# Sample attention: the compression's first layer in plain fp32 instead of split fp32r, and a second set of selected rows

## The chip, the cores and the metric

One core of a Trainium2 chip runs the kernel. The metric is device microseconds of one execution, the median of several runs. Engines: PE is TensorE (PEld its weight loads), DVE VectorE, ACT ScalarE, POOL GpSimd, SP SyncE.

## The reference

One step of a hybrid decoder layer for a prompt of 1024 tokens and for 8 sample sequences with 4 new tokens each. The change is in the native sparse attention of the samples. Each sequence has 4096 past rows in two paged caches (compressed branch and selected branch). The compressed branch cuts the past rows into chunks of 16, takes a two-layer perceptron over two neighbouring chunks, and attends over the 255 results:

```
ch  = kv.reshape(n_chunks, 16, 2, KV_HEADS, 64)
h_a = einsum('nsckd,csdh->nckh', ch, w1[:, 0]);  h_b = einsum('nsckd,csdh->nckh', ch, w1[:, 1])
hid = gelu(h_a[:-1] + h_b[1:] + c0)
ckv = einsum('nckh,chd->nckd', hid, w2) + b2
```

Its softmax picks 16 blocks of 64 rows of the selected cache; the second branch attends over those, a third over a window of 512 rows, and the three are gated. All arithmetic of the reference is fp32.

## The kernel before

The program is a row of nine stages, each with one instruction list per engine; a stage ends when all engines have drained. The stage at issue is `sample_stage` (L1308 to L1804). It loops over the 8 sequences (b = 0 to 7, "batch" below). The order on each engine is written out by hand, and engines meet through counting semaphores.

A batch has two gathers of 4.19 MB, each in two halves, issued by POOL as indirect DMAs (L1407 to L1420): `xc`, the compressed cache's rows, and `xs`, the selected cache's rows. There is one buffer for each. `xc` of batch b is asked for when the 16 groups of batch b-1 have been turned, `xs` of batch b when the products of batch b-1 that read it are done (`pv_summed`, L1419). POOL's list is in order, so both go out together at the end of a batch's products, `xs` of the next batch first, then `xc` of the batch after it.

The first layer needs the gathered rows transposed. `turn(b, c, ..)` (L1432) makes for c = 0 (keys) and c = 1 (values) eight groups of four 128x128 transposes into PSUM banks 0 to 3. Each group of 128x512 is evicted twice: ACT copies it as fp32r, its high part (`highs`, L1598, instruction L1603), and DVE subtracts that from the group, its low part (`lows`, L1665, instruction L1668). The bank is free when the low part is written (L1437). `w1` is split in the same way once, by ACT (L1595) and DVE (L1660).

`hidden(b, c, part, ..)` (L1445) multiplies: for each of 8 pieces of two parts three fp32r matmuls, high by high, high by low, low by high (L1456, L1457), 512 columns in part 0 and 510 in part 1. It waits until all eight low parts of its c are there (L1446).

PE's list for batch b: `hidden(b, 1, 0)`, `fold_out(b-1)`, `hidden(b, 1, 1)`, `keys_values(b, 0)`, `keys_scores(b)` (36 transposes of `xs` and of the window, L1493, copied by ACT in L1621, and the scores, L1478), `keys_values(b, 1)` (L1472), the compressed scores (L1533), `turn(b+1, 0)`, the transposes of the probabilities (L1537), half of `hidden(b+1, 0, 0)`, sums (L1543), the other half, a small matmul, `hidden(b+1, 0, 1)`, the spread mask (L1556), half of `turn(b+1, 1)`, two small transposes (L1561, L1563), the other half, the transposed probabilities (L1571) and the products with the values (L1583 to L1589). DVE's list puts `lows(b+1, 0)` around the softmax of the compressed scores and `lows(b+1, 1)` behind `nb`, the row maxima that L1563 has turned (L1790 to L1792). ACT's list has `highs(b+1, 0)` and `highs(b+1, 1)` after the exponential of the compressed scores, ahead of the exponentials of the selected scores. So the seven rounds b = 0 to 6 prepare the next batch; before them stands a start-up that turns and multiplies batch 0.

`k.buf` places tiles in one SBUF arena; `kT` (the turned selected keys) shares the place of the high parts of c = 0.

Of the kernel before, what the change touches and what calls it, by code (L numbers as in the profile page):

```python
# [27 lines left out]
ACT = mybir.ActivationFunctionType  # L28
# [42 lines left out]
MASKW = SEQ + WINDOW + P + PCMP + 1  # L71
COMPRESSED = 32 * 512 + 64 * P
SPLIT = 9 * KD * DE + 4 * D + 4 * DE


class Kernel:


    def __init__(self, nc, ctx):
# [25 lines left out]
        self.compressed = {}  # L105
        for n, tensors in enumerate(((("c_x_high", 16 * 512, F32R), ("c_x_low", 16 * 512, F32R),
                                      ("c_w1_high", 32 * P, F32R), ("c_w1_low", 32 * P, F32R)),
                                     (("below_w1", 32 * 512 + 32 * P, F32), ("c_w1_raw", 32 * P, F32)))):
            with ExitStack() as places:
                for name, words, dtype in tensors:  # L110
                    self.compressed[name] = places.enter_context(nc.sbuf_tensor(name, [P, words], dtype))
        slots = [(m, u) for m in range(3) for u in range(2)]
# [1195 lines left out]
def sample_stage(k, d, stash, ident):  # L1308
# [6 lines left out]
    SELW, ALLW = 2 * 512 + NNEW, 2 * 512 + P + 2 * NNEW  # L1315
    A = k.compressed
    base = k.low
    w1_raw, w1_high, w1_low = (shaped(A[n][:, :], (2, 16, P)) for n in ("c_w1_raw", "c_w1_high", "c_w1_low"))
    x_high, x_low = (shaped(A[n][:, :], (2, 8, KVH * CN)) for n in ("c_x_high", "c_x_low"))
    kT = k.buf(KVH * CN * 8)  # L1320
    k.low = base + COMPRESSED
    xc, xs, xw = k.buf(2, CHW), k.buf(2, CHW), k.buf(4, KVW)
    w2, b1, pe_in = k.buf(2, HD), k.buf(2), k.buf(2, 16)
# [18 lines left out]
    chunk_ready = sem("chunk_ready")  # L1342
    xc_loaded, xs_loaded = k.own_sem("s_xc_loaded"), k.own_sem("s_xs_loaded")
    small_loaded, dve_step = sem("small_loaded"), sem("step")
    stored = [sem(f"stored{u}") for u in (0, 1)]
    c0_summed, c0_ready, w1_ready, w1_split = sem("c0_summed"), sem("c0_ready"), sem("w1_high"), sem("w1_split")
    turned, high_copied, low_copied = sem("chunks_turned"), sem("chunks_high"), sem("chunks_low")
    hid_summed, cubed, sig_ready, hid_ready = sem("hid_summed"), sem("cubed"), sem("sigmoid"), sem("hid_ready")
# [13 lines left out]
    def sync(sp):  # L1362
        for to, src in ((w1_raw, d["cmp_w1"].rearrange("p (c j n) -> p c j n", c=2, j=16)),
                        (w2, d["cmp_w2"].rearrange("p (c n) -> p c n", c=2)), (b1, d["cmp_b1"]),
                        (pe_in, d["pe"].rearrange("p (c j) -> p c j", c=2)), (b2k, d["cmp_b2k"]),
                        (b2v, d["cmp_b2v"].partition_broadcast(P).rearrange("p o n -> p (o n)"))):
            sp.dma_start(to, src).then_inc(params_loaded, 16)
# [27 lines left out]
    def gpsimd(pool):  # L1395
# [18 lines left out]
        gather(0, xc, xc_loaded, "cache_cmp")  # L1414
        gather(0, xs, xs_loaded, "cache_slc")
        for b in range(1, NSEQ):
            pool.wait_ge(turned, 16 * b)
            gather(b, xc, xc_loaded, "cache_cmp")
            pool.wait_ge(pv_summed, b)  # L1419
            gather(b, xs, xs_loaded, "cache_slc")  # L1420

    pages_loaded = k.own_sem("s_pages_loaded")

    def tensor(pe):
        pe.wait_ge(params_loaded, 96)
        for c in range(2):
            for j in range(16):
                ins = nc.tensor.matmul(ps[:, 7, c:c + 1], w1_raw[:, c, j], pe_in[:, c, j:j + 1],
                                       start=(j == 0), stop=(j == 15))
        ins.then_inc(c0_summed, 1)  # L1430

        def turn(b, c, pieces):  # L1432
            pe.wait_ge(xc_loaded, 32 * b + 32)
            for s2 in pieces:
                n = 16 * b + 8 * c + s2
                if n >= 4:
                    pe.wait_ge(low_copied, n - 3)  # L1437
                for h in range(KVH):
                    for half in range(2):
                        at = ((c * KVH + h) * CSTR + 2 * s2) * HD  # L1440
                        to = ps[:, s2 % 4].rearrange("p (n h) -> p h n", h=KVH)[:, h, half * P:(half + 1) * P]
                        ins = nc.tensor.transpose(to, xc[:, half, at:at + P], ident)  # L1442
                ins.then_inc(turned, 1)

        def hidden(b, c, part, pieces=range(8)):  # L1445
            pe.wait_ge(low_copied, 16 * b + 8 * c + 8)  # L1446
            if part == 0 and pieces[0] == 0 and b:
                if c == 0:
                    pe.wait_ge(win_read, b)
                else:  # L1450
                    pe.wait_ge(imp_ready, b)
            n = KVH * (CN - part)
            for s2 in pieces:
                m = part * 8 + s2
                ins = None
                for a, v in ((w1_high, x_high), (w1_high, x_low), (w1_low, x_high)):  # L1456
                    ins = nc.tensor.matmul(ps[:, 4 + c, 0:n], a[:, c, m], v[:, c, s2, KVH * part:KVH * part + n],  # L1457
                                           start=(m == 0 and a is w1_high and v is x_high),
                                           stop=(m == 15 and a is w1_low))
            if part == 1:  # L1460
                ins.then_inc(hid_summed, 1)
# [20 lines left out]
        def keys_scores(b):  # L1482
            pe.wait_ge(xs_loaded, 32 * b + 32)
            pe.wait_ge(q_ready, b + 1)
# [26 lines left out]

        pe.wait_ge(w1_split, 1)
        turn(0, 0, range(8))
# [3 lines left out]
        for b in range(NSEQ):  # L1517
# [46 lines left out]
            if more:  # L1564
                turn(b + 1, 1, range(4, 8))
                pe.wait_ge(low_copied, 16 * (b + 1) + 16)
            for half in range(2):
# [10 lines left out]
            pe.wait_ge(act_pT, b + 1)  # L1578
            pe.wait_ge(dve_pT, b + 1)
            for n in range(8):  # L1580
                for j in range(J):
# [10 lines left out]
    def scalar(act):  # L1592
        act.wait_ge(params_loaded, 96)
        for c in range(2):
            nc.scalar.activation(w1_high[:, c].rearrange("p j n -> p (j n)"),  # L1595
                                 w1_raw[:, c].rearrange("p j n -> p (j n)"), ACT.Copy).then_inc(w1_ready, 1)

        def highs(b, c, pieces):  # L1598
            if b:
                act.wait_ge(hid_summed, 2 * b - 1 + c)  # L1600
            for s2 in pieces:
                act.wait_ge(turned, 16 * b + 8 * c + s2 + 1)
                nc.scalar.activation(x_high[:, c, s2], ps[:, s2 % 4], ACT.Copy).then_inc(high_copied, 1)  # L1603

# [4 lines left out]

        highs(0, 0, range(8))  # L1610
        highs(0, 1, range(8))
        sigmoid(0, 0)
        for b in range(NSEQ):
# [17 lines left out]
            if more:  # L1631
                highs(b + 1, 0, range(8))
                highs(b + 1, 1, range(8))
            act.wait_ge(nb_ready, b + 1)
# [13 lines left out]
    def vector(dve):  # L1648
# [8 lines left out]
        dve.wait_ge(c0_ready, 1)  # L1657
        for c in range(2):
            dve.wait_ge(w1_ready, c + 1)
            ins = nc.vector.tensor_tensor(w1_low[:, c].rearrange("p j n -> p (j n)"),  # L1660
                                          w1_raw[:, c].rearrange("p j n -> p (j n)"),
                                          w1_high[:, c].rearrange("p j n -> p (j n)").bitcast(F32), ALU.subtract)
        ins.then_inc(w1_split, 1)

        def lows(b, c, pieces):  # L1665
            for s2 in pieces:
                dve.wait_ge(high_copied, 16 * b + 8 * c + s2 + 1)
                nc.vector.tensor_tensor(x_low[:, c, s2], ps[:, s2 % 4], x_high[:, c, s2].bitcast(F32), ALU.subtract  # L1668
                                        ).then_inc(low_copied, 1)

        def cube(b, c):
# [37 lines left out]

        lows(0, 0, range(8))  # L1710
        lows(0, 1, range(8))
        cube(0, 0)
        gelu(0, 0)
        for b in range(NSEQ):
# [26 lines left out]
            nc.vector.tensor_scalar(st[:, 1:2], st[:, 0:1], -ATT_SCALE, None, ALU.mult).then_inc(cmp_max, 1)  # L1741
            if more:
                lows(b + 1, 0, range(2))
# [4 lines left out]
            if more:  # L1748
                lows(b + 1, 0, range(2, 8))
            dve.wait_ge(cmp_turned, b + 1)  # L1750
# [39 lines left out]
            nc.vector.tensor_copy(nb, ps[:, 6, 0:2]).then_inc(nb_ready, 1)  # L1790
            if more:
                lows(b + 1, 1, range(8))  # L1792
            dve.wait_ge(probs_turned, 3 * b + 2)
# [1441 lines left out]
```

## Time and profile before

| | |
|---|---|
| median of 3 runs (lowest, highest) | 2823.49 us (2822.08, 2826.85) |
| the profiled execution | 2820.2 us |
| its span, first to last instruction | 2818.4 us |
| mean granted TensorE clock | 0.885 of full speed |
| sample stage, by the first parameter load and the last store's end | about 984.7 to 1545.3 us |

The page gives each engine's busy time, the span in 40 slices, the DMA queues, the chain of work that ended last, and groups of instructions. The chain of waits can also be listed in order of time; the timeline lists instructions; a table by stretch gives busy time, granted clock and DMA load between two times. A matmul's own duration overlaps the next one, so its price in a stream is the distance from start to start.

### The profile page before, as it was taken

To read this page: it belongs to the slowest core of one execution; us is meant where nothing else is said; L and a number is where in the kernel's file an instruction comes from. 1 tells how busy PE (TensorE), PEld (TensorE's weight loads), DVE (VectorE), ACT (ScalarE), POOL (GpSimd) and SP (SyncE) were. 2 spreads that over 40 slices of the span, in tenths; PEclk is the share of its full clock that TensorE was granted. 3 is DMA by queue.
4 is the path that set the end of the run, shared out by engine and by line. 5 is a ranking of instruction groups with operands and counts; after the bars stand their busy time and mean duration, and the time that the engine had idled before them with its cause. 6 is when DMAs were issued, how large, how long until landed. Compare 5 with 4: busy or idle time off the path is not lost.

```text
span 2818.4 us, 34190 instructions
## 1 busy us (share of the span) xinstructions
PE 2326.8 (83%) x12790; PEld 1822.4 (65%) x12790; DVE 1400.5 (50%) x2176; ACT 995.1 (35%) x1265; POOL 235.8 (8%) x193
## 2 busy tenths in 40 slices
PE   8999999958988878888886088898962999999980
PEld 8999999954434365656654087554531888888870
DVE  4311233124555434444443765242342999999974
ACT  3111111112222323332332512211421877777762
POOL 0000000001121100000000200100002111111102
PEclk9999999958998979999897567799975999999995
DMA  4232333350000053333332301542215999999957
GB/s 158 112 127 75 111 120 128 111 158 27 8 5 8 12 217 128 127 128 128 128 128 81 112 12 58 150 163 83 89 62 201 412 412 415 414 414 411 413 235 283
DMA packets 109189, 462.59 MB, mean 164 GB/s; under 512 B 21088, under 2 KB 53904, under 8 KB 91208
## 3 DMA queue, kind: packets, MB, share of 16 engines
q1 hardware_dynamic: 73544, 321.77, 29.9%
q0 software_dynamic: 12448, 93.35, 8.1%
q10 hardware_dynamic: 23104, 46.20, 4.4%
q8 instruction: 63, 1.03, 0.1%
q14 instruction: 30, 0.25, 0.0%
HBM read 389.11 MB, written 79.05 MB: 166 GB/s over the span
## 4 chain that ended last, share of the span: by engine, by line
PE 69%; DVE 11%; DMA 9%; issue 5%; ACT 3%; POOL 1%; SPq 1%; ACTq 1%; DVEq 0%; POOLq 0%; PEldq 0%
PE ps L252 11%; PE ps L254 11%; PE ps L253 11%; PE ps L2398 4%; PE ps L1457 4%; PE ps L2323 4%; PE ps L1958 3%; DMA arena<-in_cache_slc,arena 3%; PE ps L1105 2%; PE ps L1087 2%; DVE c_x_low L1668 1%; DMA arena<-in_rope 1%; PE ps L2816 1%; PE ps L1493 1%; PE ps L1583 1%
## 5 line engine op out<-in xcount | busy, mean ns | idle before, releaser
L2948 DVE TENSOR_TENSOR e_low<-e_raw,e_high 128x2048 fp32r<-128x2048 f32 x192 | 430.5, 2283 | 55.7 <-ACT e_high L2886 55.7
L2886 ACT ACTIVATE e_high<-e_raw 128x2048 fp32r<-128x2048 f32 x192 | 356.7, 1912 | 18.9 <-ACT arena L2905 18.9
L252 PE MATMUL ps<-e_high,e_x_high 128*128 128x512 f32 x512 | 203.2, 397 | 10.1 <-DVE e_low L2948 7.5
L254 PE MATMUL ps<-e_high,e_x_low 128*128 128x512 f32 x512 | 200.9, 392 | 0.0
L253 PE MATMUL ps<-e_low,e_x_high 128*128 128x512 f32 x512 | 200.5, 392 | 0.0
L252 PE MATMUL ps<-h_high,wc_high 128*128 128x352 f32 x576 | 187.8, 326 | 1.3 <-ACTq L610 1.3
L253 PE MATMUL ps<-h_low,wc_high 128*128 128x352 f32 x576 | 186.2, 323 | 0.0
L254 PE MATMUL ps<-h_high,wc_low 128*128 128x352 f32 x576 | 185.9, 323 | 0.0
L252 PE MATMUL ps<-w_high,h_high 128*128 128x256 f32 (+1 forms) x576 | 174.0, 302 | 7.8 <-DVE w_low L436 4.9
L254 PE MATMUL ps<-w_high,h_low 128*128 128x256 f32 (+1 forms) x576 | 173.0, 300 | 0.0
L253 PE MATMUL ps<-w_low,h_high 128*128 128x256 f32 (+1 forms) x576 | 172.9, 300 | 0.0
L1169 ACT ACTIVATE arena<-ps 128x1024 f32<-128x1024 f32 x74 | 75.7, 1025 | 255.4 <-PE ps L1090 141.4
L1958 PE MATMUL ps<-arena 128*128 (+1 forms) x512 | 77.8, 304 | 90.4 <-DVE arena L2042 90.4
L1958 PEld LDWEIGHTS ps<-arena 128*128 128x128 f32 x512 | 77.8, 246 | 90.8 <-issue 90.8
L2398 PE MATMUL ps<-arena 128*128 128x512 f32 x288 | 128.6, 601 | 3.1 <-POOL arena L2213 3.1
L2323 PE MATMUL ps<-arena 128*128 128x352 f32 x384 | 122.7, 481 | 7.6 <-DVE arena L2517 6.4
L1603 ACT ACTIVATE c_x_high<-ps 128x512 fp32r<-128x512 f32 x128 | 70.6, 593 | 155.1 <-PE ps L1442 154.7
L1457 PE MATMUL ps<-c_x_high,c_w_high 128*128 128x512 f32 (+1 forms) x256 | 109.2, 427 | 13.6 <-DVE c_x_low L1668 13.6
L252 PEld LDWEIGHTS ps<-e_high,e_x_high 128*128 128x128 f32 x512 | 97.3, 190 | 29.9 <-issue 10.7
L252 PEld LDWEIGHTS ps<-w_high,h_high 128*128 128x128 f32 x576 | 111.0, 193 | 8.3 <-issue 8.3
L621 ACT ACTIVATE arena<-ps 128x352 f32<-128x352 f32 x72 | 33.5, 465 | 230.8 <-PE ps L254 230.8
L253 PEld LDWEIGHTS ps<-w_low,h_high 128*128 128x128 f32 x576 | 111.3, 193 | 0.0
(530 smaller groups left out, 4759.6 us busy)
## 6 DMA issues: line engine op xcount, KB each, us to landing
e_raw<-in_w_gate SPq DMA_DIRECT2D x32, 2048.0 KB, 10.0
e_raw<-in_w_up SPq DMA_DIRECT2D x32, 2048.0 KB, 9.5
e_raw<-in_w_down SPq DMA_DIRECT2D x32, 2048.0 KB, 10.5
scratch_yb<-arena ACTq DMA_DIRECT2D x32, 512.0 KB, 11.2
scratch_zT<-arena ACTq DMA_DIRECT2D x24, 528.0 KB, 2.7
wc_raw<-in_w_cols SPq DMA_DIRECT2D x24, 512.0 KB, 5.4
arena<-in_x_all SPq DMA_DIRECT2D x18, 512.0 KB, 3.5
scratch_yb<-arena SPq DMA_DIRECT2D x16, 512.0 KB, 5.5
```

Of the source, the lines that this page charges most:

```text
L252: nc.tensor.matmul(out, ah, bh, start=start, stop=False)
L253: nc.tensor.matmul(out, ah, bl, start=False, stop=False)
L254: return nc.tensor.matmul(out, al, bh, start=False, stop=stop)
L1087: nc.tensor.matmul(out, key[a][r, b * P:(b + 1) * P], qr[q][r, i % 2], start=(m == 0), stop=False)
L1169: nc.scalar.activation(prob[:, s % NP].rearrange("p a n -> p (a n)"), ps[:, bank:bank + 2].rearrange("p a n -> p (a n)"), ACT.Exp, scale=A ...
L1457: ins = nc.tensor.matmul(ps[:, 4 + c, 0:n], a[:, c, m], v[:, c, s2, KVH * part:KVH * part + n], start=(m == 0 and a is w1_high and v is x_ ...
L1603: nc.scalar.activation(x_high[:, c, s2], ps[:, s2 % 4], ACT.Copy).then_inc(high_copied, 1)
L1958: ins = nc.tensor.matmul(ps[:, u, h * P + SUB * n:h * P + SUB * (n + 1)], kh[:, u, h, n], qh[:, h, bass.ds(i * P + SUB * n, SUB)], start=T ...
L2323: ins = nc.tensor.matmul(ps[:, 2 * (n % 2) + s, 0:W3], w[:, s, c, b * P:(b + 1) * P], oT[:, s, c, g * W3:(g + 1) * W3], start=(c == 0), st ...
L2398: ins = nc.tensor.matmul(ps[:, 4 + 2 * u + half], mg[:, u, c], wo[:, c, half * 512:(half + 1) * 512], start=(c == 0), stop=(c == KD - 1))
L2886: nc.scalar.activation(high[m][:, c], raw[m][u][:, c], ACT.Copy).then_inc(high_ready[m], 1)
L2948: nc.vector.tensor_tensor(low[m][u][:, c], raw[m][u][:, c], high[m][:, c].bitcast(F32), ALU.subtract).then_inc(split_ready[m], 1)
```

## The change

The high and low parts go. ACT copies each turned group once, as fp32 (`copies`); `lows`, the split of `w1` and their semaphores are gone; `hidden` makes one fp32 matmul per piece where there were three fp32r ones. The place that is saved holds a second set of `xs`, chosen by `b % 2`, each with its own semaphore. `xs` of batch 1 is asked for right behind that of batch 0; from batch 2 on `xs` of batch b is asked for once the products of batch b-2 are done, ahead of `xc` of batch b, so a batch earlier than before. The order of the calls in the lists of PE and ACT stays; from DVE's the `lows` are taken out. The rest of the diff renames semaphores (`low_copied` to `copied`) and picks `xs = xs_pair[:, b % 2]` where it is read.

```diff
-    w1_raw, w1_high, w1_low = (shaped(A[n][:, :], (2, 16, P)) for n in ("c_w1_raw", "c_w1_high", "c_w1_low"))
-    x_high, x_low = (shaped(A[n][:, :], (2, 8, KVH * CN)) for n in ("c_x_high", "c_x_low"))
-    kT = k.buf(KVH * CN * 8)
-    k.low = base + COMPRESSED
-    xc, xs, xw = k.buf(2, CHW), k.buf(2, CHW), k.buf(4, KVW)
+    turned_x = k.buf(2, 8, KVH * CN)
+    kT = turned_x[:, 0].rearrange("p s n -> p (s n)")
+    w1 = k.buf(2, 16, P)
+    xc, xs_pair, xw = k.buf(2, CHW), k.buf(2, 2, CHW), k.buf(4, KVW)
...
         gather(0, xc, xc_loaded, "cache_cmp")
-        gather(0, xs, xs_loaded, "cache_slc")
+        gather(0, xs_pair[:, 0], xs_loaded[0], "cache_slc")
         for b in range(1, NSEQ):
+            if b >= 2:
+                pool.wait_ge(pv_summed, b - 1)
+            gather(b, xs_pair[:, b % 2], xs_loaded[b % 2], "cache_slc")
             pool.wait_ge(turned, 16 * b)
             gather(b, xc, xc_loaded, "cache_cmp")
-            pool.wait_ge(pv_summed, b)
-            gather(b, xs, xs_loaded, "cache_slc")
...
-                for a, v in ((w1_high, x_high), (w1_high, x_low), (w1_low, x_high)):
-                    ins = nc.tensor.matmul(ps[:, 4 + c, 0:n], a[:, c, m], v[:, c, s2, KVH * part:KVH * part + n],
-                                           start=(m == 0 and a is w1_high and v is x_high),
-                                           stop=(m == 15 and a is w1_low))
+                ins = nc.tensor.matmul(ps[:, 4 + c, 0:n], w1[:, c, m], turned_x[:, c, s2, KVH * part:KVH * part + n],
+                                       start=(m == 0), stop=(m == 15))
...
-        pe.wait_ge(w1_split, 1)
         turn(0, 0, range(8))
...
-        for c in range(2):
-            nc.scalar.activation(w1_high[:, c].rearrange("p j n -> p (j n)"),
-                                 w1_raw[:, c].rearrange("p j n -> p (j n)"), ACT.Copy).then_inc(w1_ready, 1)
...
-                nc.scalar.activation(x_high[:, c, s2], ps[:, s2 % 4], ACT.Copy).then_inc(high_copied, 1)
+                nc.scalar.activation(turned_x[:, c, s2], ps[:, s2 % 4], ACT.Copy).then_inc(copied, 1)
...
-        def lows(b, c, pieces):
-            for s2 in pieces:
-                dve.wait_ge(high_copied, 16 * b + 8 * c + s2 + 1)
-                nc.vector.tensor_tensor(x_low[:, c, s2], ps[:, s2 % 4], x_high[:, c, s2].bitcast(F32), ALU.subtract
-                                        ).then_inc(low_copied, 1)
```

## Rows read from the trace of the kernel before

**Rows 1.** The page's chain of work that ended last, by engine.
```profile
PE 69%; DVE 11%; DMA 9%; issue 5%; ACT 3%; POOL 1%; SPq 1%; ACTq 1%; DVEq 0%; POOLq 0%; PEldq 0%
```
**Rows 2.** Chain of waits, batch 2 and round 2: start us, us, what.
```profile
1162.46 0.34 PE ps L1589 x2
...
1164.31 15.30 DMA arena<-in_cache_slc,arena
...
1179.65 5.38 PE ps L1493 x24
...
1194.21 0.49 ACT c_x_high L1603
...
1196.62 3.60 DVE c_x_low L1668 x6
...
1224.47 2.72 PE ps L1583 x64
```
**Rows 3.** The waits, sample stage: who waited for whom, us in total, times, longest.
```profile
PE ps L1493 <- DMA arena<-in_cache_slc,arena: 16.2, 6, 4.2
```
**Rows 4.** By stretch, L1493 to L1472, batches 2 to 7: bounds, length, busy, PEclk, DMA, GB/s.
```profile
1179.65:1189.74 10.09, 9.21 (x76) 7.26 (x76) 0.69 (x1) 6.25 (x12) 0.00 (x0) 0.73 0.70 297
1244.09:1254.39 10.30, 9.42 (x76) 7.27 (x76) 0.69 (x1) 6.24 (x12) 0.00 (x0) 0.71 0.81 344
1308.52:1316.75 8.23, 6.70 (x79) 4.88 (x77) 2.34 (x4) 5.84 (x12) 0.00 (x0) 1.00 0.98 419
1373.12:1382.15 9.03, 8.15 (x77) 6.37 (x77) 0.69 (x1) 5.96 (x12) 0.00 (x0) 0.82 0.87 372
1440.05:1449.16 9.11, 8.23 (x76) 6.29 (x76) 0.70 (x1) 6.03 (x12) 0.00 (x0) 0.81 0.77 328
1505.24:1514.47 9.23, 8.35 (x77) 6.57 (x77) 0.69 (x1) 6.31 (x12) 0.00 (x0) 0.82 0.00 0
```
**Rows 5.** Timeline, hidden of batch 2: second and last matmul of each part of 24.
```profile
1163.05 0.39 PE L1457 MATMUL ps<-c_x_low,c_w_high 128*128 128x512 f32 x1
...
1168.07 0.39 PE L1457 MATMUL ps<-c_x_high,c_w_low 128*128 128x512 f32 x1
...
1169.28 0.40 PE L1457 MATMUL ps<-c_x_low,c_w_high 128*128 128x510 f32 x1
...
1174.44 0.39 PE L1457 MATMUL ps<-c_x_high,c_w_low 128*128 128x510 f32 x1
```
**Rows 6.** Eight plain fp32 matmuls of the merge stage (L2398): in the chain, and by stretch.
```profile
1955.29 6.87 PE ps L2398 x16
...
1955.29:1962.16 6.87, 6.87 (x19) 3.04 (x18) 0.69 (x1) 2.37 (x3) 0.00 (x0) 1.00 0.17 66
```
**Rows 7.** Timeline, PE in round 0: late transposes and products.
```profile
1087.52 2.36 PE L1442 MATMUL ps<-arena 128*128 128x128 f32 x16 [1.14 <-DVE c_x_low L1668]
...
1094.41 3.64 PE L1583 MATMUL ps<-arena 128*32 128x128 f32 x64 [0.84 <-DVE arena L1797]
```
**Rows 8.** Timeline, the start-up.
```profile
1012.70 6.22 PE L1442 MATMUL ps<-arena 128*128 128x128 f32 x32 [4.78 <-DVE c_w_low L1660]
...
1017.89 2.71 DVE L1668 TENSOR_TENSOR c_x_low<-ps,c_x_high 128x512 fp32r<-128x512 f32 x4 [0.16 <-ACT c_x_high L1603]
1018.08 1.57 ACT L1603 ACTIVATE c_x_high<-ps 128x512 fp32r<-128x512 f32 x3 [0.22 <-PE ps L1442]
...
1032.50 4.46 ACT L1603 ACTIVATE c_x_high<-ps 128x512 fp32r<-128x512 f32 x8 [12.84 <-PE ps L1442]
1033.13 4.87 DVE L1668 TENSOR_TENSOR c_x_low<-ps,c_x_high 128x512 fp32r<-128x512 f32 x8 [12.53 <-ACT c_x_high L1603]
```
**Rows 9.** DMA: GB/s from 1155 to 1225 us in 40 slices of 1.75 us; a start-up stretch.
```profile
GB/s 0 0 9 0 0 321 290 253 346 431 440 432 442 423 423 414 432 330 133 10 0 0 0 0 5 9 0 0 0 0 0 0 0 0 5 0 0 0 0 0
...
1018.00:1036.00 18.00, 16.17 (x88) 13.04 (x87) 5.34 (x9) 5.07 (x10) 0.00 (x0) 1.00 0.00 0
```
**Rows 10.** Chain of waits, batch 4: the first part of hidden where no gather was waited for.
```profile
1294.33 7.29 PE ps L1457 x24
```

More of the change, by code:

```diff
@@ L71 @@
 MASKW = SEQ + WINDOW + P + PCMP + 1
-COMPRESSED = 32 * 512 + 64 * P
 SPLIT = 9 * KD * DE + 4 * D + 4 * DE
@@ L104, in __init__ @@
                     self.projected[name] = places.enter_context(nc.sbuf_tensor(name, [P, words], dtype))
[L105 to L111, printed above, removed]
         slots = [(m, u) for m in range(3) for u in range(2)]
@@ L1315, in sample_stage @@
     SELW, ALLW = 2 * 512 + NNEW, 2 * 512 + P + 2 * NNEW
-    A = k.compressed
-    base = k.low
-    w1_raw, w1_high, w1_low = (shaped(A[n][:, :], (2, 16, P)) for n in ("c_w1_raw", "c_w1_high", "c_w1_low"))
-    x_high, x_low = (shaped(A[n][:, :], (2, 8, KVH * CN)) for n in ("c_x_high", "c_x_low"))
-    kT = k.buf(KVH * CN * 8)
-    k.low = base + COMPRESSED
-    xc, xs, xw = k.buf(2, CHW), k.buf(2, CHW), k.buf(4, KVW)
+    turned_x = k.buf(2, 8, KVH * CN)
+    kT = turned_x[:, 0].rearrange("p s n -> p (s n)")
+    w1 = k.buf(2, 16, P)
+    xc, xs_pair, xw = k.buf(2, CHW), k.buf(2, 2, CHW), k.buf(4, KVW)
     w2, b1, pe_in = k.buf(2, HD), k.buf(2), k.buf(2, 16)
@@ L1342, in sample_stage @@
     chunk_ready = sem("chunk_ready")
-    xc_loaded, xs_loaded = k.own_sem("s_xc_loaded"), k.own_sem("s_xs_loaded")
+    xc_loaded, xs_loaded = k.own_sem("s_xc_loaded"), [k.own_sem(f"s_xs_loaded{u}") for u in range(2)]
     small_loaded, dve_step = sem("small_loaded"), sem("step")
     stored = [sem(f"stored{u}") for u in (0, 1)]
-    c0_summed, c0_ready, w1_ready, w1_split = sem("c0_summed"), sem("c0_ready"), sem("w1_high"), sem("w1_split")
-    turned, high_copied, low_copied = sem("chunks_turned"), sem("chunks_high"), sem("chunks_low")
+    c0_summed, c0_ready = sem("c0_summed"), sem("c0_ready")
+    turned, copied = sem("chunks_turned"), sem("chunks_copied")
     hid_summed, cubed, sig_ready, hid_ready = sem("hid_summed"), sem("cubed"), sem("sigmoid"), sem("hid_ready")
@@ L1362, in sync @@
     def sync(sp):
-        for to, src in ((w1_raw, d["cmp_w1"].rearrange("p (c j n) -> p c j n", c=2, j=16)),
+        for to, src in ((w1, d["cmp_w1"].rearrange("p (c j n) -> p c j n", c=2, j=16)),
                         (w2, d["cmp_w2"].rearrange("p (c n) -> p c n", c=2)), (b1, d["cmp_b1"]),
@@ L1427, in tensor @@
             for j in range(16):
-                ins = nc.tensor.matmul(ps[:, 7, c:c + 1], w1_raw[:, c, j], pe_in[:, c, j:j + 1],
+                ins = nc.tensor.matmul(ps[:, 7, c:c + 1], w1[:, c, j], pe_in[:, c, j:j + 1],
                                        start=(j == 0), stop=(j == 15))
@@ L1436, in turn @@
                 if n >= 4:
-                    pe.wait_ge(low_copied, n - 3)
+                    pe.wait_ge(copied, n - 3)
                 for h in range(KVH):
@@ L1445, in hidden @@
         def hidden(b, c, part, pieces=range(8)):
-            pe.wait_ge(low_copied, 16 * b + 8 * c + 8)
+            pe.wait_ge(copied, 16 * b + 8 * c + 8)
             if part == 0 and pieces[0] == 0 and b:
@@ L1454, in hidden @@
                 m = part * 8 + s2
-                ins = None
-                for a, v in ((w1_high, x_high), (w1_high, x_low), (w1_low, x_high)):
-                    ins = nc.tensor.matmul(ps[:, 4 + c, 0:n], a[:, c, m], v[:, c, s2, KVH * part:KVH * part + n],
-                                           start=(m == 0 and a is w1_high and v is x_high),
-                                           stop=(m == 15 and a is w1_low))
+                ins = nc.tensor.matmul(ps[:, 4 + c, 0:n], w1[:, c, m], turned_x[:, c, s2, KVH * part:KVH * part + n],
+                                       start=(m == 0), stop=(m == 15))
             if part == 1:
@@ L1482, in keys_scores @@
         def keys_scores(b):
-            pe.wait_ge(xs_loaded, 32 * b + 32)
+            xs = xs_pair[:, b % 2]
+            pe.wait_ge(xs_loaded[b % 2], 32 * (b // 2) + 32)
             pe.wait_ge(q_ready, b + 1)
@@ L1565, in tensor @@
                 turn(b + 1, 1, range(4, 8))
-                pe.wait_ge(low_copied, 16 * (b + 1) + 16)
+                pe.wait_ge(copied, 16 * (b + 1) + 16)
             for half in range(2):
@@ L1579, in tensor @@
             pe.wait_ge(dve_pT, b + 1)
+            xs = xs_pair[:, b % 2]
             for n in range(8):
@@ L1592, in scalar, with copies @@
     def scalar(act):
-        act.wait_ge(params_loaded, 96)
-        for c in range(2):
-            nc.scalar.activation(w1_high[:, c].rearrange("p j n -> p (j n)"),
-                                 w1_raw[:, c].rearrange("p j n -> p (j n)"), ACT.Copy).then_inc(w1_ready, 1)
-        def highs(b, c, pieces):
+        def copies(b, c, pieces):
             if b:
@@ L1608, in sigmoid @@
                                  ).then_inc(sig_ready, 1)
-        highs(0, 0, range(8))
-        highs(0, 1, range(8))
+        copies(0, 0, range(8))
+        copies(0, 1, range(8))
         sigmoid(0, 0)
@@ L1631, in scalar @@
             if more:
-                highs(b + 1, 0, range(8))
-                highs(b + 1, 1, range(8))
+                copies(b + 1, 0, range(8))
+                copies(b + 1, 1, range(8))
             act.wait_ge(nb_ready, b + 1)
@@ L1657, in vector @@
         dve.wait_ge(c0_ready, 1)
[L1658 to L1663, printed above, removed]
-        def lows(b, c, pieces):
-            for s2 in pieces:
-                dve.wait_ge(high_copied, 16 * b + 8 * c + s2 + 1)
-                nc.vector.tensor_tensor(x_low[:, c, s2], ps[:, s2 % 4], x_high[:, c, s2].bitcast(F32), ALU.subtract
-                                        ).then_inc(low_copied, 1)
         def cube(b, c):
@@ L1708, in final @@
             ins.then_inc(out_ready, 1)
-        lows(0, 0, range(8))
-        lows(0, 1, range(8))
         cube(0, 0)
@@ L1741, in vector @@
             nc.vector.tensor_scalar(st[:, 1:2], st[:, 0:1], -ATT_SCALE, None, ALU.mult).then_inc(cmp_max, 1)
-            if more:
-                lows(b + 1, 0, range(2))
             dve.wait_ge(cmp_exp, b + 1)
@@ L1747, in vector @@
             nc.vector.tensor_scalar(p[:, 0:SCMP], p[:, 0:SCMP], st[:, 2:3], None, ALU.mult).then_inc(cmp_probs, 1)
-            if more:
-                lows(b + 1, 0, range(2, 8))
             dve.wait_ge(cmp_turned, b + 1)
@@ L1790, in vector @@
             nc.vector.tensor_copy(nb, ps[:, 6, 0:2]).then_inc(nb_ready, 1)
-            if more:
-                lows(b + 1, 1, range(8))
             dve.wait_ge(probs_turned, 3 * b + 2)
```

## The prediction

> **What bounds the kernel now.** I read the page's chain first: PE carries 69% of the span and DMA 9% [rows 1], so what PE does in its stream is paid in full, and what it waits for is worth looking at one wait at a time. Then the chain of waits of the sample stage in order of time. One batch of it shows three waits the change touches [rows 2]. The products of a round end at 1162.80 (1162.46 + 0.34); then both gathers start, and the transposes of the selected keys (L1493) begin only at 1179.65, with the landing of the first. Later DVE writes low parts until 1200.22 (1196.62 + 3.60), and hidden starts behind that. The gather looks like 15.30 us, but PE is not idle for it: it runs 48 matmuls of hidden meanwhile. So I went to the table of waits: PE stood before L1493 for that gather 16.2 us in all batches together, six times, 4.2 us at most [rows 3]. That, and not 15 us per batch, is what a second set of rows can give back directly. The reader should see there that a long piece of the chain is no measure of what removing it is worth.
>
> **The change part by part.** Terms are against the profiled execution, 2820.2 us (span 2818.4), which lies 3.3 us under the median of 2823.49; I apply the sum to the median.
>
> *Three fp32r matmuls become one fp32 matmul.* In a stream the 512-column matmuls start 228.2 ns apart ((1168.07 - 1163.05) / 22) and the 510-column ones 234.5 ns ((1174.44 - 1169.28) / 22) [rows 5], so a piece costs 684.6 or 703.5 ns. The same shape in plain fp32 stands in the merge stage: eight matmuls are sixteen instructions in 6.87 us at a granted clock of 1.00, 429.4 ns each [rows 6]. A piece becomes 2 x 429.4 = 858.8 ns, at 510 columns in proportion 855.4. That is 174.2 and 151.9 ns more; 8 batches x 2 c x 8 pieces make 128 of each: 22.3 + 19.4 = **+41.7 us**, all in PE's stream and so all on the path. Bounds: nothing in the trace runs this form faster than 429.4, so +41.7 is also the lower end; upper, since 858.8 is 3.8 times 228.2: if a piece takes full four times what an fp32r matmul takes on these very tiles, 912.8 and 938.0 ns, or 17.5 us on top. I take the lower end, since rows 6 has the same instruction, type and width; only the source tile differs.
>
> *The wait for the selected rows.* The gather for the next batch now goes out in the POOL slot where that of the same batch went, a whole round (some 64 us) before it is read: **-16.2 us** [rows 3].
>
> *The clock behind that wait.* From the first L1493 to the end of the scores takes 8.23 us where PE had not stood (clock 1.00) and 10.09, 10.30, 9.03, 9.11 and 9.23 us in five others, with the granted clock between 0.71 and 0.82, so partly at 1.2 instead of 2.4 GHz [rows 4]. The excess is 1.86 + 2.07 + 0.80 + 0.88 + 1.00 = **-6.6 us**. Between 0 (it falls anyhow) and 6.6; I take all of it, because the one batch of rows 4 without the wait had none. At 8.23 us ACT's copies set the pace (5.84 us busy), so nothing more comes from there.
>
> *Low parts of c = 0, rounds 0 to 6.* DVE's six low parts end at 1200.22. ACT's first copy ends at 1194.70 [rows 2] and the next follow 0.55 us apart ((4.46 - 0.60) / 7, taking the first of the eight at 0.60) [rows 8]; the eighth ends at 1198.56, and PE can keep that pace. hidden starts 1.66 us earlier, seven times: **-11.6 us**. DVE's softmax of the compressed scores, which had two low parts ahead of it, comes earlier too but is covered by the copies.
>
> *Low parts of c = 1.* Here DVE wrote none before `nb`, so the second half of the turning stood 1.14 us with ACT's copies done [rows 7]. That wait goes; the last copies and the exponentials of the selected scores behind them on ACT move by as much: 7 x 1.14 = **-8.0 us**. What is late next there is ACT itself.
>
> *Start-up.* PE waited 4.78 us for the split of w1 [rows 8]. What is late next is the first gather of `xc`, asked for just before; both gathers of that time move 8.4 MB, so I allow it 0.3 us: -4.5 us (bounds 0 and -4.8). hidden waits for the last ACT copy in place of the last low part: 1020.60 - 1019.65 and 1038.00 - 1036.96, -0.95 and -1.04. Together **-6.5 us**.
>
> *What I cost at nothing.* ACT's copies cost as much in fp32 as in fp32r and are as many. The freed DVE time is covered elsewhere: what is left of it on the path stands above. On POOL each round issues the same four halves in the same order at the same time; the gather moved past the wait for `turned` and past `xc`, but that wait had long been met there. Two new issues at the start put 4.19 MB behind batch 0's rows, into a stretch in which DMA moved nothing for 18 us [rows 9]; without that gap they would cost the next `xc` some 10 us (at 420 GB/s). SP's queue keeps its list; its 512 KB window load meets the same gathers as before.
>
> Sum: 41.7 - 16.2 - 6.6 - 11.6 - 8.0 - 6.5 = **-7.2 us**, 2816.3 us on the median.
>
> **One rule of the Trainium skill against the rows.** Rows 6 shows a plain fp32 matmul as two instructions of 429.4 ns. The Trainium skill, page "FP8 and Floating Point Precision", section "TensorE Precision Notes", says that true fp32 takes four passes through the array. Read as a rule, four passes stand where the split made three, a third more: by the 228.2 and 234.5 ns of rows 5 the first term would be 59 us instead of 41.7. The count agrees with rows 6, but a pass there takes 214.7 ns, less than rows 5 have, so the measured row decides for the sum.
>
> **The rivals.**
>
> *Slower: the passes keep their pace.* Place: hidden, 256 pieces. If the stream is held by reading the moving tile, an fp32 piece costs four fp32r matmuls of rows 5 and not 3.8, and 17.5 us come on top: +10.3 us, 2833.8. It decides from 7.2 / 512 = 14 ns per instruction on; slower by what can be told from 25 ns on (12.8 us). For it: rows 5 is 6% above the pace of rows 6, on tiles that stay in use, and the 510-column part, which begins two columns in, is slower still. Against it: rows 6 is a measured stream of the same form. Chance 0.07.
>
> *The freed time meets another wait.* The second transfer, `xc` of the next batch, still follows `xs` in the queue: the burst ends at about 1188.5, in slice 19 of rows 9, 26 us after the products. PE will want it, by the terms above, at about 1189 (hidden 2.6 us longer, then 8.23 for the keys, then about 2.8 to the turning). That is a tie, with some 1 us of slack because ACT is busy with the exponential when the turning starts. If it lands late, or the clock falls behind hidden as before, up to the 6.6 us of rows 4 is not won: -0.6 us, 2822.9. For it: the tie. Against it: two transfers, unchanged, had landed within 26 us. Chance 0.15.
>
> *More is won: the clock at the end of a round.* The 64 products took 3.64 us in one round and 2.72 in another [rows 7, 2], and the first part of hidden behind such a round 7.29 us [rows 10] against 24 x 0.228 = 5.5. Both excesses are 0.9 + 1.8 = 2.7 us a round. The standing of 1.14 us ahead of it [rows 7] goes, and hidden fills PE for longer. If half of 7 x 2.7 = 19 us goes, the sum is -16.6, 2806.9; all of it, 2797. Against it: the wait for the exponentials right before the products stays. Chance 0.18.
>
> *It does not do what it says*: the rows still come late. They are asked for one round ahead of use and needed 26 us for both transfers, so I give this 0.01; it would leave +15.6 (7.2 us of gain lose 16.2 and 6.6), 2839.
>
> **How the numbers follow.** The forecast itself has 0.59. Its own spread, from the clock term (0 to 6.6), the start-up (0 to 4.8) and some 5 us of pace, is about 5 us either way, 2811 to 2822. A measurement of this kernel can tell about 0.2%, 5.6 us, from no change. Of the 0.59, 0.41 lie beyond that and 0.18 within. Faster: 0.41 + 0.18 = 0.59. Same: 0.18 + 0.15 = 0.33. Slower: 0.07 + 0.01 = 0.08. The range is 2803 to 2825: down to the half of the third rival and a little more, up over the second; what it leaves out is the first rival and the far end of the third.
>
> **What would show it.** In the changed profile: L1493 without a DMA wait; L1493 to L1472 near 8.2 us at clock 1.00 in every batch; 512 hidden instructions 429 ns apart, 6.9 us a part; turning's second half with no wait for DVE; hidden of c = 0 starting 1.7 us sooner after the exponential; the start-up's first turning near 1008 us. I would be wrong if hidden's instructions stand 440 ns or more apart, if `turn` waits for `xc`, or if the clock falls elsewhere in the round.

## The result and the profile after

The changed kernel took 2796.19 us (median of 4 runs, 2790.09 to 2804.97) beside 2825.17 us before (4 runs, 2822.08 to 2834.69): a ratio of 0.9894 [0.9858, 0.993]. A second measurement gave 2791.42 beside 2827.02 us, 0.9863 [0.9829, 0.9897]. The forecast was 2816.3 us, 7.2 us won, with a range down to 2803; some 29 to 36 us were won.

The two lines of the page that answer to [rows 1]: engines' busy time, and the chain by engine.

```profile
PE 2343.3 (84%) x12534; PEld 1760.2 (63%) x12534; DVE 1319.3 (47%) x2046; ACT 983.6 (35%) x1263; POOL 233.9 (8%) x193
...
PE 73%; DVE 9%; DMA 7%; ACT 5%; issue 2%; POOL 1%; SPq 1%; ACTq 1%; DVEq 0%; POOLq 0%; PEldq 0%
```

PE's share of the chain rises from 69 to 73%, those of DVE and DMA fall: the kernel waits less and multiplies more. The chain of waits of batch 2, in order of time, answers to [rows 2]:

```profile
1155.46 8.90 PE ps L1445 x16
1164.37 0.56 PE ps L1498 x2
1164.92 7.04 PE ps L1445 x16
1171.96 0.60 PE ps L1455 x4
1172.56 0.60 PE ps L1481 x4
...
1185.18 3.82 ACT arena L1586 x8
1189.01 0.04 issue
1189.05 3.70 PE ps L1445 x8
...
1214.22 3.36 PE ps L1571 x64
```

`hidden` (now L1445) runs into the selected keys (now L1481) with no gather between them. Behind the softmax of the compressed scores eight copies by ACT follow each other 0.48 us apart (3.82 / 8), and the next `hidden` starts behind the last one; no DVE write stands there. But the first part of `hidden` took 8.90 us where the second took 7.04, and the products (now L1571) still 3.36. The same stretches by window (length, busy time of PE, PEld, DVE, ACT, POOL, granted clock, DMA share, GB/s):

```profile
1155.46:1164.37 8.91, 8.91 (x18) 3.69 (x18) 1.37 (x7) 0.00 (x0) 3.75 (x4) 0.79 0.89 348
1164.92:1171.96 7.04, 7.04 (x19) 2.96 (x20) 1.20 (x6) 0.00 (x0) 0.00 (x0) 1.00 1.01 433
1172.56:1180.78 8.22, 6.69 (x77) 4.87 (x77) 2.27 (x4) 5.90 (x12) 0.00 (x0) 1.00 0.65 276
```

The third line answers to [rows 4]: the keys to the end of their scores take 8.22 us at a clock of 1.00, and so in all seven batches. The 0.79 of the first line, behind the products, is a mean of the two levels: part of that `hidden` ran at 0.50, the rest at 1.00. The waits of PE in the sample stage, for [rows 3, 7]:

```profile
PE ps L1558 <- ACT arena L1622: 15.7, 8, 2.0
...
PE ps L1445 <- ACT arena L1586: 8.5, 9, 1.0
...
PE ps L1432 <- DMA arena<-in_cache_cmp,arena: 1.9, 3, 1.3
```

No wait for `in_cache_slc` is left, and none of a matmul for a low part. What stayed is the wait for the exponentials ahead of L1558, 2.0 us in each of the seven rounds.

**A ruler.** Everything outside the sample stage is the same code, yet the rest of the span lay between 2260.7 and 2275.7 us over the profiled executions of this study. So I also compare the stage by itself, from its first parameter load to the end of its last products: 553.7 and 555.9 us in two profiles of the kernel before, 529.4 and 526.1 in two of the changed one, 24 to 30 us less. Two profiles of one kernel differ by 2 and 3 us there; the stage of every other kernel below is from one profile, so differences of that size between them show nothing.

### The profile page after: what moved, and what is told of

Its sections match the earlier page's. It is cut to its first block, busy times and chain, and to the rows that moved or that the text cites. A ratio compares the mean times of both kernels' runs of the same rounds, so it can differ in the third digit from the quotient of the medians.

```text
span 2803.0 us, 33542 instructions
## 1 busy us (share of the span) xinstructions
PE 2343.3 (84%) x12534; PEld 1760.2 (63%) x12534; DVE 1319.3 (47%) x2046; ACT 983.6 (35%) x1263; POOL 233.9 (8%) x193
## 4 chain that ended last, share of the span: by engine, by line
PE 73%; DVE 9%; DMA 7%; ACT 5%; issue 2%; POOL 1%; SPq 1%; ACTq 1%; DVEq 0%; POOLq 0%; PEldq 0%
PE ps L244 11%; PE ps L246 11%; PE ps L245 11%; PE ps L1445 8%; PE ps L2360 5%; PE ps L2285 4%; PE ps L1920 3%; PE ps L1097 2%; PE ps L1079 2%; ACT arena L1586 2%; DMA arena<-in_cache_cmp,arena 1%; DMA arena<-in_rope 1%; PE ps L2778 1%; PE ps L1571 1%; DVE arena L1968 1%
## 5 line engine op out<-in xcount | busy, mean ns | idle before, releaser
L1445 PE MATMUL ps<-arena 128*128 128x510 f32 (+1 forms) x512 | 233.0, 607 | 8.5 <-ACT arena L1586 8.5
L1445 PEld LDWEIGHTS ps<-arena 128*128 128x128 f32 x512 | 95.7, 193 | 122.4 <-issue 111.3
L1920 PEld LDWEIGHTS ps<-arena 128*128 128x128 f32 x512 | 79.7, 251 | 91.7 <-issue 91.7
L1586 ACT ACTIVATE arena<-ps 128x512 f32<-128x512 f32 x128 | 64.7, 594 | 177.3 <-PE ps L1432 177.3
L244 PEld LDWEIGHTS ps<-e_high,e_x_high 128*128 128x128 f32 x512 | 97.5, 191 | 30.0 <-issue 10.7
## 6 DMA issues: line engine op xcount, KB each, us to landing
e_raw<-in_w_gate SPq DMA_DIRECT2D x32, 2048.0 KB, 10.2
scratch_yb<-arena ACTq DMA_DIRECT2D x32, 512.0 KB, 10.7
```

Source lines behind the costliest of these rows:

```text
L244: nc.tensor.matmul(out, ah, bh, start=start, stop=False)
L1445: ins = nc.tensor.matmul(ps[:, 4 + c, 0:n], w1[:, c, m], turned_x[:, c, s2, KVH * part:KVH * part + n], start=(m == 0), stop=(m == 15))
L1586: nc.scalar.activation(turned_x[:, c, s2], ps[:, s2 % 4], ACT.Copy).then_inc(copied, 1)
L1920: ins = nc.tensor.matmul(ps[:, u, h * P + SUB * n:h * P + SUB * (n + 1)], kh[:, u, h, n], qh[:, h, bass.ds(i * P + SUB * n, SUB)], start=T ...
```

## The experiments

All kernels and what they gave (us is the median; the ratio is to the kernel before on the same chip, and a row without a ratio is one execution):

| kernel | first layer | low parts written | sets | stage us | us | ratio |
|---|---|---|---|---|---|---|
| before | split | yes | 1 | 553.7, 555.9 | | 1 |
| fp32_alone | fp32 | yes, unread | 1 | 564.0 | 2834.74 | 1.0038 [1.0018, 1.0059] |
| with_lows | fp32 | yes, unread | 2 | 553.6 | 2822.04 | 0.9981 [0.9964, 0.9999] |
| fp32_one_set | fp32 | no | 1 | 533.5 | 2807.07 | 0.9934 [0.991, 0.9958] |
| the change | fp32 | no | 2 | 529.4, 526.1 | 2791.42 | 0.9863 [0.9829, 0.9897] |
| three_fp32r | high parts, thrice | no | 2 | 502.9 | 2769.14 | 0.9781 [0.9748, 0.9813] |
| three_fp32r_xc_first | the same | no | 2 | 495.9 | 2773.39 | |
| before_filler | split | yes | 1 | 537.0 | 2812.66 | 0.9962 [0.9945, 0.9978] |
| filler | fp32 | no | 2 | 515.4 | 2788.23 | 0.989 [0.9841, 0.9939] |
| moved_only | fp32 | no | 2 | 509.2 | 2780.45 | |
| work_moved | fp32 | no | 2 | 502.8 | 2776.4 | 0.9838 [0.9793, 0.9882] |

**The two kernels again** (`after_again`, `before_again`). No edit.

> The changed kernel itself, for a second trace. Theory A (the terms of the sum, mis-sized, and a clock that falls less often): 2788 to 2805 us, about 1.0% under the kernel before; the time of an execution follows the granted clock, and in the sample stage (535 us where the first trace had 537) the rows of hidden, of the copies and of L1493 to L1472 repeat; what differs between the two traces is how many rounds end at the low clock. Theory B (a lucky draw of the clock in the whole program): nearer to 2816, under half a per cent faster.

> The kernel before, for a second trace. If the first trace is typical, its sample stage lasts about 554 us again, with some 90 us at the low clock between its first and its last round. If the changed kernel's gain comes partly from the clock, this trace has again several rounds in which hidden or the keys begin at the low clock, in other rounds than the first; if the first trace was an odd one, its stage is 10 us shorter.

They gave the second figures above: the changed kernel within the range of theory A, the stage of the kernel before at 555.9 us, typical, and a spread of 2 to 3 us for one kernel's stage.

**One part at a time.** From the kernel before to the changed one in three steps. `fp32_alone` multiplies in fp32 but still has DVE write a low part of every group, which PE waits for, and keeps one set of rows and the old order of the gathers; `with_lows` adds the second set; the change takes the low parts out. `fp32_one_set` takes the other way round.

```diff
+                nc.vector.tensor_tensor(dead[:, s2 % 4], ps[:, s2 % 4], turned_x[:, c, s2], ALU.subtract).then_inc(copied, 1)
...
-    xc, xs_pair, xw = k.buf(2, CHW), k.buf(2, 2, CHW), k.buf(4, KVW)
+    xc, xs, xw = k.buf(2, CHW), k.buf(2, CHW), k.buf(4, KVW)
```

The first line alone against the changed kernel is `with_lows`, the last two with the old order of gathers `fp32_one_set`, both together `fp32_alone`.

> The fp32 half of the change alone: one set of selected rows, gathers in the old order. Theory A: hidden lasts 2.6 us longer behind each round's gather and covers most of the 16 us of waiting by itself, so L1493 waits only some 4 us in all; with +41 for hidden, about -25 for the low parts and -7.5 at the start-up it lands 5 to 15 us under the kernel before. Rival, each term of my sum by itself: the waiting stays 16 us, the clock behind it 6.6 us, and the kernel is 5 to 16 us slower than before.

> The changed kernel with DVE's low parts put back as dead work: each group is subtracted into a scratch tile, and hidden and turn wait for it as before. Theory A (two waits of 2.2 and 1.45 us per round, and some 2.5 us at the start-up): 25 to 30 us slower than the changed kernel. My sum's sizes (1.66 and 1.14 us and 2.0): 20 to 22 us slower. If low parts were covered by the clock or by the gathers: under 10.

> The first layer of the compression in fp32 alone: DVE still writes a low part of every piece, into a tile that nothing reads, PE still waits for it, there is one set of selected rows and their gather goes out where it did before. Theory (terms are not additive: a longer hidden covers the gather's landing and keeps PE in work, so the swap costs far less than its 41.7 us): sample stage of some 560 us against 554 to 556 before, 5 to 13 us slower than before in all, the wait at the selected keys 3 to 5 us in seven rounds in place of 15 to 16. Rival (the terms as I summed them, each by itself): stage of some 595 us, 35 to 42 us slower, the wait at the keys still above 12 us.

The swap to fp32, by its terms +41.7 us less 4.5 for the split of `w1`, cost the stage 8 to 10 us (and 0.38% of the time, 10.7 us). The second set gave 10.4 us on top of it, or 4 to 7 without low parts. Taking the low parts out gave 24 to 28 us (30.5 with one set). The theories of `with_lows` and `fp32_alone` came out near what they said. In `fp32_one_set` the wait did (3.6 us), the time did not: some 19 us under the kernel before where 5 to 15 were expected. PE's wait for the selected rows in `fp32_alone`, and below it in `fp32_one_set`:

```profile
PE ps L1480 <- DMA arena<-in_cache_slc,arena: 3.5, 4, 1.4
```

```profile
PE ps L1479 <- DMA arena<-in_cache_slc,arena: 3.6, 4, 1.1
```

The longer `hidden` hides most of the gather by itself: 16.2 us [rows 3] become 3.5 with one set. And the clock behind that wait is back already; three of the seven batches of `fp32_alone`, keys to end of scores, for [rows 4]:

```profile
1113.84:1122.04 8.20, 6.69 (x77) 4.87 (x77) 1.35 (x2) 5.82 (x12) 0.00 (x0) 1.00 0.89 378
1181.43:1189.65 8.22, 6.69 (x78) 4.87 (x76) 2.34 (x4) 5.82 (x12) 0.00 (x0) 1.00 0.70 296
...
1379.99:1388.19 8.20, 6.69 (x76) 4.88 (x77) 1.48 (x3) 5.81 (x12) 0.00 (x0) 1.00 0.88 376
```

So the parts are not worth the same in any order. Summed over the rounds from the timeline of PE, in us (the first row over seven rounds, the others over eight; `after_again` for the change):

| PE's stretch | before | fp32_alone | with_lows | the change |
|---|---|---|---|---|
| `hidden(b, 1, ..)` and the fold | 91.8 | 106.5 | 102.6 | 102.6 |
| small products, wait for the selected rows | 21.4 | 8.6 | 4.8 | 4.8 |
| keys to end of scores | 72.3 | 65.7 | 65.8 | 65.8 |
| `turn(b+1, 0)` to the sums | 84.0 | 90.5 | 88.7 | 72.4 |
| sums to spread | 73.5 | 86.7 | 86.7 | 86.7 |
| spread to transposed probabilities | 65.7 | 65.0 | 65.0 | 54.8 |
| products | 37.0 | 35.9 | 34.6 | 35.8 |

The first row should have grown by 7 x 2.61 = 18.3 us (151.9 + 174.2 ns for each of eight pieces); it grew by 10.8 to `with_lows`, since `hidden` no longer started at a low clock there. Of the 27 to 29 us by which the swap fell short of its terms, the first three rows show 23: 12.8 of the wait, 6.6 behind it and 3.6 (18.3 less 14.7) in `hidden`.

**What fp32 costs now.** Three fp32r matmuls on the high parts only, in place of the fp32 one; the low parts' share of the first layer is left out. `three_fp32r_xc_first` also asks for the chunks ahead of the selected rows.

```diff
+                for r in range(3):
+                    ins = nc.tensor.matmul(ps[:, 4 + c, 0:n], w1_high[:, c, m],
+                                           turned_x[:, c, s2, KVH * part:KVH * part + n],
```

> Two sets, no low parts, but each piece as three fp32r matmuls, all three on the high parts (the low parts' share of the products is left out). Against the changed kernel it shows the price of fp32 alone. If PE's stream is all that counts: 41 us less than the changed kernel. Theory A, with the gather of the compressed rows as the next bound: PE reaches turn 2.6 us earlier in every round, the rows land no sooner, so L1432 waits for the DMA about 2.5 us in seven rounds and only 20 to 32 us are won.

> Three fp32r matmuls of the high parts, two sets, no low parts (the low parts' share left out), and now the compressed rows ahead of the selected ones in POOL's list. If the wait of L1432's counterpart for the compressed rows was what ate half of the price of fp32, that wait goes (11 us in the trace) and the kernel comes out about 2758 us, 33 to 41 us under the changed one; if something else ate it, it stays at 2769.

The first was 22 us faster than the changed kernel, not 41.7, as theory A had it. A wait took the place, in `three_fp32r` and below it with the chunks first:

```profile
PE ps L1439 <- DMA arena<-in_cache_cmp,arena: 11.0, 7, 2.5
```

```profile
PE ps L1439 <- DMA arena<-in_cache_cmp,arena: 1.2, 1, 1.2
```

With the chunks first the stage gained 30 to 34 us over the change. The one execution of it, 2773.39 us, was not faster than `three_fp32r`, and not the 2758 expected: by the whole time this expectation missed. Most of what the stage lacks of 41.7 us went at the clock: in this kernel the products took 4.9 to 5.05 us in six of the seven rounds, and three of seven `hidden` started slow, some 23 us over the full-clock length in all, against 14 to 16.4 in the change.

**The clock at the end of a round.** Dead matmuls in PE's stream, ahead of its wait for the exponentials: two fp32 ones in the changed kernel (`filler`), six fp32r ones in the kernel before (`before_filler`).

```diff
+                for r in range(6):
+                    nc.tensor.matmul(ps[:, 5], w1_high[:, 0, 0], x_high[:, 0, 0], start=True, stop=True)
```

> The changed kernel with two dead fp32 matmuls into an unused bank in the 1.9 us in which PE stands for the exponentials at the end of a round. Clock theory: the products behind it run at the full clock (L1571 to L1577 2.9 us in place of 4.4) and the next hidden never starts low; 7 rounds x 1.5 us less what the dead work overhangs, so 6 to 12 us faster than the changed kernel. Rival (the clock falls because of the copies and waits after it, not of this one): no change or up to 3 us slower.

> The kernel before, with six fp32r matmuls of 512 columns, whose result nobody reads, put in PE's stream ahead of its wait for the exponentials of the selected scores. Theory (part of what the change won is clock that the kernel before lost at the end of a round, because PE stood there): the 64 products take 2.9 us in every round in place of up to 5, the first part of hidden behind them starts at full clock, 14 to 20 us faster than before, near 2808; the wait for the selected rows stays at some 16 us. Rival (the clock at the end of a round is not set by that standing): no faster, or slower by the six matmuls, 1.3 us a round.

The products of four rounds by window (columns as above): before, then `before_filler`.

```profile
1094.41:1099.46 5.05, 5.05 (x76) 3.74 (x76) 2.59 (x4) 0.63 (x1) 0.00 (x0) 0.50 0.01 2
1158.51:1162.72 4.21, 4.21 (x77) 3.42 (x77) 2.59 (x4) 0.63 (x1) 0.00 (x0) 0.68 0.02 4
1224.47:1228.13 3.66, 3.66 (x76) 2.87 (x76) 2.59 (x4) 0.63 (x1) 0.00 (x0) 0.78 0.01 4
1288.98:1294.02 5.04, 5.04 (x76) 3.74 (x76) 2.59 (x4) 0.63 (x1) 0.00 (x0) 0.50 0.01 3
```

```profile
1087.06:1089.96 2.90, 2.90 (x76) 2.11 (x76) 2.13 (x4) 0.63 (x1) 0.00 (x0) 1.00 0.01 3
1150.58:1153.48 2.90, 2.90 (x77) 2.11 (x77) 2.13 (x4) 0.63 (x1) 0.00 (x0) 1.00 0.00 0
1211.63:1214.53 2.90, 2.90 (x76) 2.11 (x76) 2.13 (x4) 0.74 (x2) 0.00 (x0) 1.00 0.02 6
1274.85:1277.75 2.90, 2.90 (x76) 2.11 (x76) 2.13 (x4) 0.63 (x1) 0.00 (x0) 1.00 0.03 6
```

A clock of 0.50 is 1.2 GHz throughout, 1.00 is 2.4. With the dead work the products took 2.90 us in all seven rounds of both kernels and every `hidden` behind them started at full clock (12.1 us a batch in `before_filler`, against up to 14.1). The kernel before became 17 to 19 us shorter in its stage, although it did more, and its wait for the selected rows grew:

```profile
PE ps L1493 <- DMA arena<-in_cache_slc,arena: 18.2, 7, 3.4
```

The whole program was 0.38% faster, 10.7 us, less than the 14 to 20 expected. On the changed kernel the stage fell by 11 to 14 us, but the time's ratio, 0.989 [0.9841, 0.9939], cannot be told from the change without it. That filling this place keeps the clock up through the products is shown by both stages; how much of it a whole execution keeps is less sure. In three rounds of `before_filler` the clock fell earlier, in the second turning (9.45 us from the spread to the transposed probabilities, 8.65 in the other four), and was back before the products. That the standing itself lowers the clock is not shown: the dead matmuls shorten the stand, and they also put multiplications into a stretch that from the spread to the products holds only transposes and stands. No run separates the two.

**Real work in that place.** Two pieces of `hidden(b+1, 1, 0)` are done where the dead matmuls stood, since the groups they read are copied by then; `work_moved` also asks for the chunks first.

```diff
-            hidden(b, 1, 0)
+            hidden(b, 1, 0, range(2 if b else 0, 8))
...
+                hidden(b + 1, 1, 0, range(2), 2)
```

> A version meant to beat both: the changed kernel with two pieces of hidden of the next batch (c = 1, part 0) in that same standing time, so that real work fills it, and the compressed rows ahead of the selected ones in POOL's list. Clock theory: 1.7 us less of hidden at the head of each of seven rounds and 1.4 us less for the products, some 20 us under the changed kernel, 2770. Rival (only the moved work counts): 12 us, 2779. If the order of the gathers were of no use, L1432's counterpart would wait for the compressed rows.

> The changed kernel with two pieces of the second half of hidden for the next batch put ahead of the wait for the exponentials, the gathers in the order of the changed kernel (selected rows first). Theory (with the rounds shorter, the chunks, second in the queue, land after PE wants them): the turning waits 1 to 3 us a round for them, sample stage of 505 to 515 us against 502.8 with the chunks first. Rival (the order of the gathers is indifferent): no wait for the chunks, stage within 2 us of 502.8.

In `work_moved` the first of six rounds took 58.9 us and the other five 58.2 each, where the change has 61.4; the products took 2.90 us, and the chunks were waited for 0.4 us once. In `moved_only` they were waited for again:

```profile
PE ps L1432 <- DMA arena<-in_cache_cmp,arena: 4.1, 4, 1.3
```

That kernel's stage is 6.4 us longer (509.2 against 502.8): with shorter rounds the order of the two gathers counts, and its rival falls. `work_moved`, 2776.4 us, leaves nothing out; its time lies between the 2770 and the 2779 us of its two theories, and its stage is 23 to 27 us shorter than that of the change. It is faster than the kernel before, 0.9838 [0.9793, 0.9882]; by the whole time it can't be told from the change, 0.9863 [0.9829, 0.9897].

## Why the prediction failed

**The step that failed** is "The clock behind that wait". It looked for lost clock only where a gather had been waited for [rows 4], and gave 6.6 us. Of the time that PE's stretches took over their full-clock length, the stage before held 31 and 34 us in two profiles, and the changed one 16.4 and 14: 15 to 20 us won where I had 6.6. By place, in the first profiles of both kernels and in the second: 6.7 and 2.8 us at the keys, where the term had looked; 1.7 and 5.4 from the first turning to the spread; 3.3 and 6.0 in `hidden(b, 1, ..)`; 3.4 and 6.4 from the spread to the end of the products. The stage fell by 17 to 23 us more than the 7.2 of the sum; 8 to 13 of these are the clock, 7.3 are the low parts and the start-up (below).

The prediction had rows for some of it [rows 7, 10] and kept them for a rival, "More is won: the clock at the end of a round", at 0.18. That its far end, 2797, is what was measured is luck: it left out the 7.3 us of the low parts and the start-up, and counted some 25 us of clock where 15 to 20 were won. The products keep most of their excess (35.4 and 35.8 us in eight rounds against 37.0 and 39.8), while `hidden` recovered. Of the rival's two reasons the first is wrong: it blamed the 1.14 us of standing for the low parts, but `with_lows` keeps that standing in every round, and its `hidden` started at full clock in all of them. The second, that `hidden` fills PE for longer, no run decides.

What the rows show of it: the clock falls near PE's two waits ahead of the products, first for the exponentials, then for DVE. In the changed kernel it is still 1.00 through the first wait and falls behind it. By window, round 1 through the first wait, then from there to the products; below them both waits in round 0, where it did not fall:

```profile
1145.44:1147.45 2.01, 0.00 (x2) 0.03 (x1) 0.00 (x0) 2.01 (x7) 0.00 (x0) 1.00 0.00 0
1147.45:1150.11 2.66, 1.62 (x11) 1.08 (x12) 1.35 (x4) 2.44 (x4) 0.00 (x0) 0.77 0.00 0
...
1085.55:1090.23 4.68, 1.61 (x13) 1.12 (x13) 1.36 (x4) 4.45 (x10) 0.00 (x0) 1.00 0.00 0
```

In the kernel before it had fallen ahead of the first wait in three of fourteen rounds. Where it comes back within the products (3.7 to 4.7 us, clock 0.6 to 0.8; in two rounds of the second profile before 5.05 us, back 0.3 us before their end), `hidden` starts at full clock; in the profiles of before and after, a slow start of `hidden` (1.7 to 2.2 us more) stood only behind products of 5.0 us at 0.50. The kernel before had four and three such slow starts of seven in its two profiles, the change two in one profile and none in the other, `with_lows`, whose rounds from the second on repeat to 0.06 us, none. The kernel before had late gathers and uneven rounds, and `fp32_alone` and `fp32_one_set`, where some were still late, had two slow starts each; but `three_fp32r_xc_first`, where no selected rows were late, had three. So what decides when the clock comes back stays open.

The Trainium skill has a near case: page "TensorE: Matmul & The Clock Gate", section "HAM oscillation — how this bites in real kernels", describes a kernel whose clock falls at every wait for a DMA and is paid for again in each pass of its loop, and advises to bring matmuls together between the waits. The oscillation is here too (products of 3.7 to 5.05 us in the seven rounds before, and 2.90 us once the place is filled); but the waits ahead of the products are for ACT and DVE, 2.0 us and less, and no DMA is among them.

Point by point:

- **fp32, +41.7**: right. One fp32 matmul is two instructions; three of these take 1.45 us with 0.591 for the last one, (1.45 - 0.591) / 2 = 429.5 ns apart, as in [rows 6]; the timeline of `hidden`:

```profile
1202.98 1.45 PE L1445 MATMUL ps<-arena 128*128 128x510 f32 x3
```

  The first rival wanted 14 ns more.
- **The wait for the selected rows, -16.2**: gone, as forecast, but the second set did not have to do it. 12.7 of the 16.2 us went with the longer `hidden` alone.
- **Low parts of c = 0, -11.6**: mis-sized. Per round the time from L1472 (now L1459) to `hidden` shrank by 2.19 us (10.52 to 8.33 in undisturbed rounds), not 1.66: -15.3. From the first copy's start to the last low part's end it was 6.01 us [rows 2]; now the eight copies take 3.82. I took their pace of 0.55 us from the start-up [rows 8], where ACT waits for transposes that themselves wait for DVE to free a bank. In `with_lows`, whose low parts stand as before, that wait reads:

```profile
PE ps L1433 <- DVE arena L1645: 18.2, 21, 1.1
```

  So the row gave the pace of DVE, which the change takes away, and not that of ACT: 0.48 us.
- **Low parts of c = 1, -8.0**: mis-sized. 8.64 to 7.19 us per round, 1.45 in place of 1.14: -10.2. The four last copies follow closer too, 2.06 us in the chain of batch 2 (L1586).
- **Start-up, -6.5**: near. `hidden` starts 30.1 us after the first parameter load (36.4 before), and the second turning takes 4.55 us where it took 6.2: -7.9. As said there, the first gather is late next, by 0.32 us:

```profile
1009.46 5.11 PE L1432 MATMUL ps<-arena 128*128 128x128 f32 x32 [0.32 <-DMA arena<-in_cache_cmp,arena]
```

- **The tie with the chunks**: right as a tie. PE waited 1.9 us in three rounds of one profile and not at all in the other, where one round was 0.8 us longer because its first turning ran at a mean clock of 0.71 (1115.64 to 1119.88 us). `three_fp32r`, whose rounds are 1 to 4 us shorter, waits 11.0 us.
- **What I costed at nothing** stayed so: PE's waits name neither POOL nor SP, and the new rows at the start delayed no chunks of batch 1.

With the measured sizes: 41.7 - 16.2 - 15.3 - 10.2 - 7.9 - 15 (to 20) = -22.9 to -27.9, against 24.3 to 29.8 in the stage. The whole time shows 29 to 36. Where the few us between lie is not shown: in the profiles the common code was not shorter with the change (2273.6 and 2264.0 us, against 2264.7 and 2260.7 before).

## What to carry to other kernels

When a unit of work on the busiest engine gets longer, ask what it now covers: here 37 us of added matmul time cost 8 to 10, because the same change hid a gather and kept the clock up. Look for the granted clock in every stretch that follows a stand, not only behind the wait that the change removes; and where the engine stands a few us in each round, move real work there: in `work_moved` 1.7 us of `hidden` left the head of each round, and the products behind the filled place took 2.90 us where they had taken 4.2 to 5.05 in all but one round. Where two transfers of one queue land one behind the other, as the gathers do here, the one needed first goes first, and that showed only when the rounds became short.

## What I had not expected

Dead matmuls make a kernel faster: six in each of seven rounds shortened the stage by 17 us and more, since the products went from 3.7 to 5.05 us to 2.90 and no `hidden` behind them started slow. And the waits near which the clock falls there are short: 2.0 us at most for the exponentials and 1.1 for DVE behind them, while PE stood as long or longer at a gather (4.2 us, [rows 3]).
